# Delta rule: another order of its output products, scan steps, copies of u and scaled values

**Profiler page.** How to read it: one execution, slowest core, us unless ns; L and a number is a source line. 1 busy time by engine, 2 the same in 40 slices (tenths; PEclk the granted TensorE clock), 3 DMA queues, 4 the chain that set the end, 5 groups by cost and what they waited for, 6 DMA issues and landing times. The chain is left out here.

```text
span 2337.7 us, 40766 instructions
## 1 busy us (share of the span) xinstructions
PE 2167.2 (93%) x15910; PEld 1757.0 (75%) x15910; DVE 1529.9 (65%) x1783; ACT 1193.0 (51%) x1371; POOL 399.2 (17%) x352
## 2 busy tenths in 40 slices
PE   5999999777777999999949999999999999999997
PEld 2777787666665777787848888888888888888885
DVE  4556410555453444554248988888898888889887
ACT  5232232333332333432227777677777767777775
POOL 5101110232321000001410111111111111111111
PEclk9999999999997999999969999999999999999999
DMA  8545551010012233364249999999999999999997
GB/s 299 163 144 162 145 137 59 17 39 21 30 43 64 82 100 100 113 195 171 109 176 375 372 381 384 388 389 382 383 383 383 382 389 388 383 383 383 383 382 281
DMA packets 271159, 557.60 MB, mean 239 GB/s; under 512 B 15672, under 2 KB 70045, under 8 KB 267965
## 3 DMA queue, kind: packets, MB, share of 16 engines
q1 hardware_dynamic: 261677, 530.16, 62.8%
q0 software_dynamic: 4752, 17.30, 2.8%
q10 hardware_dynamic: 4608, 8.39, 1.0%
HBM read 511.73 MB, written 44.07 MB: 238 GB/s over the span
## 5 line engine op out<-in xcount | busy, mean ns | idle before, releaser
L2693 PE MATMUL ps<-whigh,xeT 128*128 128x512 f32 x2048 | 656.8, 395 | 1.5 <-DVE xeT L2865 1.5
L2873 DVE TENSOR_TENSOR wlow<-hT,whigh 128x2048 fp32r<-128x2048 f32 x192 | 432.3, 2287 | 63.8 <-ACT whigh L2797 63.8
L2693 PEld LDWEIGHTS ps<-whigh,xeT 128*128 128x128 f32 x2048 | 385.8, 188 | 80.7 <-issue 1.9
L2693 PE MATMUL ps<-wlow,xeT 128*128 128x512 f32 x1024 | 399.6, 390 | 0.0
L2797 ACT ACTIVATE whigh<-hT 128x2048 fp32r<-128x2048 f32 x192 | 358.5, 1909 | 10.3 <-PE ps L2693 10.3
L2693 PE MATMUL ps<-whigh,hidT 128*128 128x512 f32 x1024 | 328.0, 391 | 0.0
L2873 DVE TENSOR_TENSOR wlow<-oaT,whigh 128x2048 fp32r<-128x2048 f32 x96 | 216.9, 2288 | 41.5 <-ACT whigh L2797 41.5
L2873 DVE TENSOR_TENSOR wlow<-obT,whigh 128x2048 fp32r<-128x2048 f32 x96 | 218.1, 2286 | 21.1 <-ACT whigh L2797 21.1
L2693 PEld LDWEIGHTS ps<-whigh,hidT 128*128 128x128 f32 x1024 | 192.2, 188 | 40.4
L2693 PEld LDWEIGHTS ps<-wlow,xeT 128*128 128x128 f32 x1024 | 193.3, 189 | 38.1
L2693 PE MATMUL ps<-wlow,hidT 128*128 128x512 f32 x512 | 199.3, 389 | 0.0
(11 more groups left out here) (334 smaller groups left out, 3383.8 us busy)
## 6 DMA issues: line engine op xcount, KB each, us to landing
hT<-in_w_down SPq DMA_DIRECT2D x66, 1024.0 KB, 9.2
obT<-in_w_up SPq DMA_DIRECT2D x64, 1024.0 KB, 9.5
hT<-in_w_up SPq DMA_DIRECT2D x64, 1024.0 KB, 7.2
hT<-in_w_gate SPq DMA_DIRECT2D x62, 1024.0 KB, 9.8
oaT<-in_w_down SPq DMA_DIRECT2D x62, 1024.0 KB, 7.6
oaT<-in_w_gate SPq DMA_DIRECT2D x34, 1024.0 KB, 9.2
obT<-in_w_gate SPq DMA_DIRECT2D x32, 1024.0 KB, 7.1
oaT<-in_w_ada SPq DMA_DIRECT2D x20, 1024.0 KB, 8.2
```

The costliest lines, as they stand in the source:

```text
L2693: mm = pe.matmul(out, lhs[x], rhs[y], start=start and i == 0, stop=stop and i == 2)
L2873: dve.tensor_tensor(wlow[slot][:, :], raw[(FIRST + x) % RAW_SLOTS], whigh[slot][:, :].bitcast(F32), ALU.subtract).then_inc(low_done, 1)
```

**Timings so far.**

| quantity | value |
|---|---|
| time, median of 3 runs | 2339.87 us (2337.93 to 2341.54) |
| the profiled execution's own time | 2339.39 us |
| span of the profile | 2337.7 us |
| TensorE busy, of the span | 2167.2 us (93%) |
| VectorE busy, of the span | 1529.9 us (65%) |
| ScalarE busy, of the span | 1193.0 us (51%) |
| first and last copy of u (line 1503), from the span's start | 436.3 and 708.9 us |
| stretch 592.5 to 631.4 us: TensorE, VectorE, ScalarE, GpSimd busy | 30.58, 21.04, 12.68, 10.33 us of 38.90 |
| granted TensorE clock in that stretch | 0.96 |

**Task.**

```python
def _gated_delta_chunked(q, k, v, g, beta):          # one direction; n = 8 chunks of 64 tokens
    qc, kc, vc = chunks(q), chunks(k), chunks(v)
    gc = jnp.cumsum(g.reshape(...)...)                # log decay, summed inside the chunk
    decay = jnp.where(incl, jnp.exp(jnp.where(incl, diff, 0.0)), 0.0)
    lower = jnp.where(strict, bc[..., :, None] * kk * decay, 0.0)
    rhs = jnp.concatenate([vc * bc[..., None], kc * (bc * jnp.exp(gc))[..., None]], axis=-1)
    sol = lax.linalg.triangular_solve(lower + jnp.eye(CHUNK), rhs, ...)
    u, w = sol[..., :DV], sol[..., DV:]
    qk = jnp.einsum("nbhid,nbhjd->nbhij", qc, kc) * decay

    def step(S, xs):                                  # the scan over the chunks
        v_new = u_i - w_i @ S
        o = (q_i * jnp.exp(g_i)[..., None]) @ S + qk_i @ v_new
        S = S * jnp.exp(g_last) + (k_i * jnp.exp(g_last - g_i)).T @ v_new
        return S, o
    ...

def _deltanet_branch(...):
    o = o_forward + o_backward                        # both directions
    o = o * rsqrt(mean(o * o) + RMS_EPS) * gn_w * silu(z)
```

**Modification.** Nothing is computed in another way; orders, banks and one engine change. The products of `out_states` and `out_chunks` are split by tiles into two parts each: tiles 1 and 2 go ahead of `upd` and tiles 0 and 3 behind it, the states in level 3, the values in level 4. `rows` moves from level 1 to level 2 and from bank 3 to bank 2, `tok_k` from level 3 to level 4, and the first and second `differences` on VectorE to level 3 and level 4. Behind u and w, each scan step stands ahead of the next unit's preparation, which is spread over the steps. The copies of u from PSUM move from ScalarE to VectorE. The transposes of the scaled q (`qe_turn`) go to banks 4 and 5, and the values scaled by beta (`make_vb`) go behind the copies of x into the next unit, half of them ahead of level 0's copy and half after it.

```diff
...
                         pe.wait_ge(qkT_sb, n)
+                        pe.wait_ge(diff_done, 2 * TPG * (n + 1))
                     token_major(2, n, 1, tokk_ps)
...
                     if n >= 1:
-                        pe.wait_ge(diff_done, 2 * TPG * (n + 1))
+                        pe.wait_ge(qk_done, n)
                     token_major(3, n, 0, tokq_ps)
...
                     if n >= 1:
-                        pe.wait_ge(qk_done, n)
+                        pe.wait_ge(qkT_sb, n)
                     for d in range(2):
                         for half in HALVES:
-                            mm = pe.matmul(ps[half, 5 if n == 0 else 3, d * HW:(d + 1) * HW], m["ones"][half, 0:CHUNK],
+                            mm = pe.matmul(ps[half, 5 if n == 0 else 2, d * HW:(d + 1) * HW], m["ones"][half, 0:CHUNK],
                                            gsum[d][half, :, :], start=True, stop=True)
...
                 def qe_turn(n, d):
-                    pe.wait_ge(chn_sb, 2 * n + 1 + d)
                     pe.wait_ge(qe_done, 2 * n + d + 1)
-                    turn(d, qe[d], qeT_ps)
+                    pe.wait_ge(x_done[1], n + 1)
+                    turn(4 + d, qe[d], qeT_ps)
 
...
                         pe.wait_ge(xturn_sb, n + 1)
-                        pe.wait_ge(qeT_sb, 2 * n + 2)
+                        pe.wait_ge(chn_sb, 2 * n + 2)
                         pe.wait_ge(inv0_done, 2 * n + 2)
...
                     if lv == 0:
-                        pe.wait_ge(x_done[1], n + 1)
+                        pe.wait_ge(qeT_sb, 2 * n + 2)
                     if lv < LV - 1:
...
 
-                def out_states(n):
-                    if n + 2 < NU:
-                        pe.wait_ge(diff_done, 2 * TPG * (n + 3))
-                    else:
-                        pe.wait_ge(qk_done, NU)
-                    if n >= 1:
-                        pe.wait_ge(on_done, n)
-                    begun = set()
-                    for t in range(TPG):
+                def out_states(n, tiles, begin):
+                    if begin:
+                        pe.wait_ge(qk_done, min(n + 2, NU))
+                        if n >= 1:
+                            pe.wait_ge(on_done, n)
+                    for t in tiles:
                         for d in range(2):
...
                                     pe.matmul(ps[half, 3, t * P:(t + 1) * P], qeT[n % 2][d][:, t, half], state[d][:, chunks(d).index(c), :],
-                                              start=c % 2 not in begun, stop=False, skip_group_check=True)
-                                    begun.add(c % 2)
-
-                def out_chunks(n):
+                                              start=begin and t == tiles[0] and d == 0, stop=False, skip_group_check=True)
+
+                def out_chunks(n, tiles):
                     pe.wait_ge(vnew_done[0], (n + 1) * NC1)
                     pe.wait_ge(vnew_done[1], (n + 1) * NC1)
-                    for t in range(TPG):
+                    for t in tiles:
                         for d in range(2):
...
                                                start=False, stop=d == 1, skip_group_check=True)
-                    mm.then_inc(o_ps, 1)
+                    return mm
 
...
                         inv_turn(n, lv)
-                        if n >= 1 and lv == LV - 1:
-                            out_chunks(n - 1)
-                        if n >= 1 and SPLIT + lv < NCHUNK:
-                            scan_ws(n - 1, SPLIT + lv)
+                        if n >= 1:
+                            if SPLIT + lv < NCHUNK:
+                                scan_ws(n - 1, SPLIT + lv)
+                            if lv == 3:
+                                out_states(n - 1, (1, 2), True)
+                            if lv == 4:
+                                out_chunks(n - 1, (1, 2))
                         if lv == 0:
...
                         upd(n, lv)
-                        if n >= 1 and SPLIT + lv < NC1:
-                            scan_kv(n - 1, SPLIT + lv)
+                        if n >= 1:
+                            if SPLIT + lv < NC1:
+                                scan_kv(n - 1, SPLIT + lv)
+                            if lv == 3:
+                                out_states(n - 1, (0, 3), False)
+                            if lv == 4:
+                                out_chunks(n - 1, (0, 3)).then_inc(o_ps, 1)
                         if lv == 1:
                             qk_turn(n)
-                            if more:
-                                rows(n + 1)
-                        if lv == 3:
-                            if n >= 1:
-                                out_states(n - 1)
-                            if more:
-                                tok_k(n + 1)
+                        if lv == 2 and more:
+                            rows(n + 1)
+                        if lv == 4 and more:
+                            tok_k(n + 1)
                     make_u(n)
...
                         channels(n + 1, 0)
+                    scan_ws(n, 1)
+                    if more:
+                        gram(n + 1, 0)
+                    scan_kv(n, 1)
+                    if more:
+                        tok_q(n + 1)
                     if n >= 1:
                         out_turn(n - 1)
+                    scan_ws(n, 2)
                     if more:
-                        tok_q(n + 1)
-                    for i in range(1, SPLIT):
-                        scan_ws(n, i)
-                        if more:
-                            if i == 1:
-                                gram(n + 1, 0)
-                            if i == 3:
-                                x_turn(n + 1)
-                        scan_kv(n, i)
-                        if more:
-                            if i == 1:
-                                channels(n + 1, 1)
-                                tok_v(n + 1)
-                            if i == 3:
-                                qe_turn(n + 1, 0)
-                                qe_turn(n + 1, 1)
+                        channels(n + 1, 1)
+                    scan_kv(n, 2)
+                    scan_ws(n, 3)
+                    if more:
+                        x_turn(n + 1)
+                    scan_kv(n, 3)
+                    if more:
+                        qe_turn(n + 1, 0)
+                        qe_turn(n + 1, 1)
+                        tok_v(n + 1)
                 for i in range(SPLIT, NCHUNK):
...
                         scan_kv(NU - 1, i)
-                out_states(NU - 1)
-                out_chunks(NU - 1)
+                out_states(NU - 1, (1, 2), True)
+                out_states(NU - 1, (0, 3), False)
+                out_chunks(NU - 1, (1, 2))
+                out_chunks(NU - 1, (0, 3)).then_inc(o_ps, 1)
                 out_turn(NU - 1)
...
                         act.wait_ge(o_ps, n - 1)
-                    act.activation(qeT[n % 2][d][:, :, :], ps[:, d, :], ACT.Copy).then_inc(qeT_sb, 1)
+                    act.activation(qeT[n % 2][d][:, :, :], ps[:, 4 + d, :], ACT.Copy).then_inc(qeT_sb, 1)
 
...
 
-                def make_vb(n):
+                def make_vb(n, d):
                     act.wait_ge(tokv_ps, n + 1)
-                    for d in range(2):
-                        if n >= 1:
-                            act.wait_ge(u_ps[d], n)
-                        for t in range(TPG):
-                            tt = n % GROUPS * TPG + t
-                            ins = act.activation(vb[d][:, t, :], ps[:, 2, t * P:(t + 1) * P], ACT.Copy,
-                                                 scale=tab[:, BETA, tt, head(n, d):head(n, d) + 1])
-                        ins.then_inc(vb_done, 1)
+                    if n >= 1:
+                        act.wait_ge(u_ps[d], n)
+                    for t in range(TPG):
+                        tt = n % GROUPS * TPG + t
+                        ins = act.activation(vb[d][:, t, :], ps[:, 2, t * P:(t + 1) * P], ACT.Copy,
+                                             scale=tab[:, BETA, tt, head(n, d):head(n, d) + 1])
+                    ins.then_inc(vb_done, 1)
 
...
                 channels(0, 1)
-                make_vb(0)
                 x_turned(0)
...
                     more = n + 1 < NU
+                    make_vb(n, 0)
                     for lv in range(LV):
                         inverse_turned(n, lv)
+                        if lv == 0:
+                            make_vb(n, 1)
                         if lv == 1:
                             qk_turned(n)
-                        if lv == 3 and more:
-                            decay(n + 1)
+                    if more:
+                        decay(n + 1)
                     if n >= 1:
...
                             act.wait_ge(first["out_kept"][i], 16 * GROUPS * PROJ_TILES // 4)
-                    for d in range(2):
-                        act.wait_ge(u_ps[d], n + 1)
```

(34 more changed lines are left out.)

**Predicted.** It took a chain between TensorE and VectorE, and TensorE's in-order queue, as the bound; 1.5 + 0.6 + 2.5 - 0.6 = 4.0 us a unit, 28 us over seven passages, taken as about 24: 2316 us, between 2306 and 2329.

**After the run.** The edit saved 1.5% of the run time.

The changed kernel takes 2305.28 us (median of 4 runs, 2303.88 to 2308.88) against 2340.14 us before (4 runs, 2337.93 to 2341.54): 34.9 us less, a ratio of 0.9854 with a 95% interval of 0.9837 to 0.9871.

The account below looks back on a forecast made before the run.

Parts of the forecast that it names:

- The gain at the end of level 3: End of level 3: with state products split around the update and k moved on, level 4 starts about 1.5 us sooner.
- 0.6 us for the row products: Between levels 1 and 2: row products placed beside the inverse of level 2 mostly hide, about 0.6 us gained.
- 0.2 us for ScalarE: Level 0: the scaled values hold up ScalarE's copy, a cost of some 0.2 us.
- The gain of the scan: From u to the next level 0: scan step 1 starts 1.3 us sooner, level 0 about 2.5 us sooner.
- 0.4 us back for the copies of u on VectorE: Behind u: copying u on VectorE delays the normed output by perhaps 0.4 us.
- The row it started from, 16.6 us: The unit's time from u to the next level 0, read as 607.53 - 590.89 = 16.6 us.
- the clock as a danger only: VectorE late in the scan, TensorE gaps lower its clock; 1 us lost per unit gives 2347 us; slower 0.05.
- The costs set against it: Per unit 0.6 us taken off: ScalarE's copy in level 0 some 0.2, normed output perhaps 0.4.
- the later value products take back what the earlier half gives: Level 4: later value products and the turn of k stand ahead of u, cancelling their earlier half's gain.
- the 4 us taken off for "new waits": Whole kernel: some of the 28 us over seven passages turns into new waits, leaving about 24 us.

**Why the prediction was partly right.**

The prediction had the kernel faster, by the mechanism that the runs then bore out, but 2316 us was 10.7 us too slow and its range of 2306 to 2329 us ended 0.7 us above the measured 2305.28 us (two of the four runs, 2306.54 and 2308.88 us, lie inside it).

- **The main cause is the order in which the engines take their work, TensorE's queue above all, in two halves.** With the output products, the row products and the turn of k put back into their old levels alone (with the VectorE and ScalarE steps that belong to them), a passage from unit to unit took 36.47 us and the kernel 2321.34 us. With the old order behind u alone (scan steps behind the output's turn and the next unit's preparation, on TensorE and VectorE) it took 36.82 us and the kernel 2324.78 us. The changed kernel takes 34.41 us in a passage and the kernel before 38.84. The two losses, 2.06 and 2.41 us, sum to 4.47 us, and the change gained 4.43 us. That they meet so closely is partly chance: with the old order behind u the clock fell in five of six units, before in four, while in a unit at full clock level 0 came 14.91 us after u, 0.66 us sooner than in a plain unit before, so the order is worth some 1.8 of the 2.45 us that plain units gained there. By the recorded ratios the two runs give back 0.0058 and 0.0064 of the 0.0146 that was gained, each known to about 0.003. The runs do not part TensorE's order from VectorE's, which went back with it. The Trainium skill's page "PSUM — Partial Sum Buffer", in "Engine vs sequencer instructions", says that matmuls start and complete in program order; the trace agrees at this place: before, the last level waited 1.67 us behind ready operands until 28 output products and a turn had passed, after, 0.05 us.
- **The gain at the end of level 3 was sized well.** The prediction said 1.5 us for splitting the state products around the update. From the inverse's end to level 4, 1.67 us became 0.05 us, while the half ahead of the update cost some of it back: in plain units the time from VectorE's mask of level 3 to that of level 4 fell from 5.67 to 4.34 us, 1.3 us. From the mask of level 1 to that of level 2, where the row products stood, 4.33 us became 3.46, and from there to the mask of level 3, where they now stand, 3.98 us became 3.59: 1.3 us where the prediction had 0.6, with the differences on VectorE that moved too. Over all levels the sum had 1.5 us there and 0.6 us for the row products, less 0.2 us for ScalarE. Plain units so gained more than the sum (17.3 to 17.5 us became 14.76 from level 0 to the last level, about 2.6 us), but the mean gained 1.47 us: in the changed kernel five of the seven passages took 0.9 to 3.4 us more there than the plain ones, and in the three that lost most TensorE paused 1.0 to 1.4 us with nothing in the profile that it waited for, once with a fall of the clock behind it. The last passage, which prepares no next unit, even got slower there, 16.25 us instead of 15.18.
- **The gain of the scan was mis-sized.** The prediction took 2.5 us off the stretch from u to level 0, and then 0.4 us back for the copies of u on VectorE. The stretch became 2.75 us shorter in the mean of all seven passages, 3.18 in the six behind the first and 0.16 in the first. The row it started from, 16.6 us, came from a unit in which TensorE's granted clock had fallen to the lower of its two levels (1.2 of 2.4 GHz); plain units took 15.57 us, and the changed kernel takes 13.10 to 13.12 us everywhere. So plain units gained 2.45 us, close to the 2.5 us that the prediction took off before its costs, and four units gained about 1.1 us more, in which the clock no longer falls. Of that the sum had nothing: the prediction named the clock as a danger only. With the old order behind u the falls were back, in five of six units.
- **The costs set against it did not come.** With u copied by ScalarE again the kernel took 2305.66 us and a passage 34.37 us instead of 34.41, so the 0.4 us were not there. The 0.2 us for the scaled values in level 0 were not there either: from level 0's mask to level 1's takes 3.81 us in a plain unit before and after. The prediction said that the later value products take back what the earlier half gives, and from the last level to u 5.55 us became 5.35: nearly so.
- **The step that failed is the last one of the sum, the 4 us taken off for "new waits".** The terms came to 28 us for seven passages, and no row stood behind the 4 us. The passages gave 31.0 us, 3.0 more than the terms. New losses did come, in part as TensorE's pauses, and the levels gave 3.0 us less than their terms over the seven passages; but the stretch from u to level 0 gave 4.6 us more than its terms, to which the four falls of the clock that no longer came added some 4.4 us, and the stretch from the last level to u gave 1.4 us where the sum had nothing. So the 24 us of the prediction became 32.9 us between the two profiled executions: 4.0 us that were not lost, 3.0 in the passages and 2.1 behind the last u, less 0.3 ahead of the first.
- **The 2.1 us behind the last u were not in the sum, and their cause is open.** There the products that end the last unit ran partly at the lower clock: the row of 27 state products took 3.24 us before, at a granted clock of 0.50, and 2.75 us after, at 0.61. But the time from the last u to the end of the span was 1627.5 us with the levels put back and 1632.1 us with the old order behind u, against 1630.8 before and 1628.6 after, so how much of the 2.1 us belongs to the change no run shows.
- **The earlier scan needs the scaled values moved.** Before, their eight scalings (2.17 us) were over when the turn of x came, so by the trace moving them alone would have gained nothing there; that was not run. Put back ahead of the copy of x in the changed kernel, with the turn of v right behind that of x, they held the copy until 14.04 us after u, and the kernel took 2319.89 us, 1.96 us more in a passage. With the two halves above this makes 6.4 us, more than the change gained, so it is a condition of the scan's half and not a third gain beside them. The prediction had counted this move as a small cost only.

**What to carry to other kernels.**

Where engines pass a chain back and forth, read how long after its last operand each step of the chain starts. What stands between them in the in-order queue can go beside the other engine's turn, half ahead and half behind if it is longer than one gap. Before taking a row as the price of a stretch, look at several rounds of it with the granted clock: one that holds a fall overstates the plain round and hides a gain that can come when the waits ahead of it are gone. When one step is brought forward, look for what then is the last to arrive, here the copy of x behind eight scalings, and move that too.

**What the runs showed of the hardware.**

In the kernel before no idle stretch of TensorE between the first and the last `make_u` was over 0.87 us, and yet its granted clock fell to the lower level behind u in four of six units, with about 1.1 us more each. The stretches ahead of the turn of x, by the windows of the kernel before (two units) and of the run with the old order behind u:

```profile
600.00:603.00 3.00, 1.78 (x20) 1.15 (x18) 1.93 (x10) 2.17 (x8) 1.45 (x2) 0.88 0.64 206
640.00:643.10 3.10, 1.88 (x20) 1.13 (x20) 2.03 (x9) 2.17 (x8) 1.45 (x2) 1.00 0.59 204
```

```profile
592.20:595.20 3.00, 1.49 (x12) 0.83 (x12) 2.14 (x11) 0.00 (x0) 1.45 (x2) 0.70 0.65 209
```

Two of the three led to a fall (0.88 and 0.70, then 0.50) and one did not, although 600 to 603 and 640 to 643.1 look alike: 59% and 61% busy. The Trainium skill's page "TensorE: Matmul & The Clock Gate", in "What's actually happening", says that the gate follows how busy TensorE has lately been; the falls behind waits agree, but the unit that kept its clock shows that a unit's own busy time does not settle it.

In the changed kernel TensorE also stood still three times in the middle of its work, with nothing in the profile that it waited for. Two of these pauses of over 1 us in the timeline (the idle time ahead of the row, and "issue" for what ended it):

```profile
526.44 0.40 PE L1229 MATMUL ps<-inv,xTd 64*64 64x64 f32 x11 [1.36 <-issue]
...
596.99 0.43 PE L1309 MATMUL ps<-obT,wT 128*64 128x128 f32 x3 [1.02 <-issue]
```

The third, at 663.25 us, was 1.28 us long. In the run with u copied by ScalarE, whose TensorE program is the same, two such pauses (1.36 and 1.05 us) came at the same two instructions; in the kernel before TensorE had none over 0.87 us between the first and the last `make_u`. That points to the place in TensorE's program for the first two, by one profiled execution of each kernel. The other runs have such pauses at other places in the levels: 1.10 us with the levels put back, 1.60 us with the old order behind u, 0.93 us with the scaled values ahead of the copy of x. The first pause shown was followed by a fall of the clock (0.81 in 526.9 to 529.3 us, 0.64 in the 3.5 us after), and that passage took 36.72 us where a plain one takes 33.29. What causes the pauses was not tried and stays open.
